# Differential attention: the two maps combined by one ratio per query without GpSimd, scores in 64-row tiles, o in two PSUM banks

## The diff under test

GpSimd leaves the attention. The combined map is exp1 + ratio * exp2 with ratio = lambda * z1 / z2, one number for each query, and the factor 1/z1 goes into the squares and into the normalisation of o. The zero-padded copy of the queries is gone: the scores of a map are a matmul over 64 rows of the array, map 0 on rows 0 to 63 and map 1 on rows 64 to 127, issued in turns. `scores(i)` waits for both exponentials of step i-1. The output of a head alternates between PSUM banks 6 and 7, and its transposes go back into the same bank. ScalarE copies the transposed map of step i-1 (before: of step i-2) after the exponentials of step i; the squares, the normalisation and the mix of a head come later by some steps.

```diff
@@ -49,7 +49,7 @@
 SECOND = ["q", "k", "v", "gate_s", "gk", "gv", "gq", "gate_g", "ms0", "w_branch_sb_2", "ms1", "mg0", "w_branch_gdn_2", "mg1"]
 RING2 = 4
 
-CLEARED = {"cs": 1, "qscale": 3, "qz": 5, "fill": 6, "xg": 9, "stage": 10, "wab": 11, "qs": 13, "state": 16}
+CLEARED = {"cs": 1, "qscale": 3, "fill": 4, "xg": 7, "stage": 8, "wab": 9, "qs": 11, "state": 14}
 BROADCAST = {"lambda": 1, "gt1": 3, "ffn": 11, "rbias": 12, "postb": 13}
 
 def from_where(**counts):
@@ -204,7 +204,7 @@
         xc = at(4096, NT + NC, D)
         fT = at(4096, H, S)
         fcs = at(6144, NT, H, 2 * P)
-        qz = at(4096, H, 2, S)
+        qT = at(4096, H, S)
         kT = at(8192, H, NKEY)
         hT = at(11264, KD, S)
         hcT = at(15360, KD, CTX)
@@ -244,13 +244,14 @@
         rstd = col(78, 6)
         nmax = col(84, 2)
         zsum = col(110, 4)
-        rz = col(88, 2)
+        ratio = col(88)
         lam = col(90)
         lams = col(92, 2)
         lame = col(94, 2)
-        oss = col(96, 4)
-        oln = col(100, 4)
-        orstd = col(104, 4)
+        oss = col(294, 8).rearrange("p (z q) -> p z q", z=2)
+        oln = col(302, 8).rearrange("p (z q) -> p z q", z=2)
+        orstd = col(310, 8).rearrange("p (z q) -> p z q", z=2)
+        rz = col(318, 32).rearrange("p (z q m) -> p z q m", z=H, m=2)
         gsub = col(108)
         gsub8 = col(109)
         mhc = modc.rearrange("p q (j m) -> p j q m", j=4)
@@ -449,14 +450,17 @@
                 act.wait_ge(sem("o_mm"), i)
             nc.scalar.copy(prT.rearrange("p a b -> p (a b)"), banks(4, NKEY)).then_inc(sem("prT"), 1)
 
+        def act_squares(act, h, qs_):
+
+            act.wait_ge(sem("o_mm"), NT * (h + 1))
+            for q in qs_:
+                act_link(act, nc.scalar.activation(oh[:, 0:P], ps[:, 6 + h % 2, q * P:(q + 1) * P], ACT.Square,
+                                     scale=rz[:, h, q, 0:1], accum_out=oss[:, h % 2, q:q + 1]))
+
         def act_subln(act, h):
 
-            act.wait_ge(sem("o_mm"), NT * (h + 1))
-            for q in range(NT):
-                act_link(act, nc.scalar.activation(oh[:, 0:P], ps[:, 6, q * P:(q + 1) * P], ACT.Square,
-                                     accum_out=oss[:, q:q + 1]))
-            act_link(act, nc.scalar.activation(oln, oss, ACT.Ln, scale=1.0 / P, bias=eps))
-            nc.scalar.activation(orstd, oln, ACT.Exp, scale=-0.5).then_inc(sem("rms"), 1)
+            act_link(act, nc.scalar.activation(oln[:, h % 2, :], oss[:, h % 2, :], ACT.Ln, scale=1.0 / P, bias=eps))
+            nc.scalar.activation(orstd[:, h % 2, :], oln[:, h % 2, :], ACT.Exp, scale=-0.5).then_inc(sem("rms"), 1)
 
         @block_.sync
         def _(sp):
@@ -513,18 +517,8 @@
             pool.wait_ge(sem("tables_in"), 144)
             nc.gpsimd.partition_broadcast(lamb.rearrange("p a b -> p (a b)"), lamv[0:1].rearrange("p a b -> p (a b)"), P).then_inc(sem("broadcast"), 1)
 
-            pool.wait_ge(sem("mixf_mm"), H)
-            for m in range(2):
-                o = HD * (1 - m)
-                nc.gpsimd.memset(qz[o:o + HD, :, m, :], 0.0).then_inc(sem("cleared"), 1)
-
-            for i in range(H * NT):
-                pool.wait_ge(sem("pr_scales"), i + 1)
-                e1 = ex[:, i % 2, 1, :]
-                nc.gpsimd.tensor_scalar(e1, e1, rz[:, 1:2], None, ALU.mult).then_inc(sem("map1_scaled"), 1)
-
             pool.wait_ge(sem("mod_rows"), 2)
-            pool.wait_ge(sem("rotary_q"), 2 * H + H)
+            pool.wait_ge(sem("rotary_q"), 2 * H)
             for n in range(2):
                 nc.gpsimd.partition_broadcast(gt1b[:, n * 512:n * 512 + 512], modr[32 * n:32 * n + 1, 1, :], P).then_inc(sem("broadcast"), 1)
                 pool.wait_ge(sem("broadcast"), n + 2)
@@ -763,12 +757,17 @@
                             act.wait_ge(sem("pr_turned"), i - 1)
                         nc.scalar.activation(ex[:, i % 2, m, :], banks(2 * m, NKEY), ACT.Exp, bias=nmax[:, m:m + 1],
                                              accum_out=zsum[:, 2 * (i % 2) + m:2 * (i % 2) + m + 1]).then_inc(sem("exps"), 1)
-                    if q == 2 and h >= 1:
-                        act_subln(act, h - 1)
-                    if i >= 2:
-                        act_prT(act, i - 2)
-            act_prT(act, H * NT - 2)
+                    if i >= 1:
+                        act_prT(act, i - 1)
+                    if i >= 7 and i % 4 == 3:
+                        act_squares(act, i // 4 - 1, (0, 1))
+                    if i >= 8 and i % 4 == 0:
+                        act_squares(act, i // 4 - 2, (2, 3))
+                        act_subln(act, i // 4 - 2)
             act_prT(act, H * NT - 1)
+            act_squares(act, H - 2, (2, 3))
+            act_subln(act, H - 2)
+            act_squares(act, H - 1, range(NT))
             act_subln(act, H - 1)
 
             act.wait_ge(sem("mixa"), H)
@@ -1084,7 +1083,7 @@
                 pe.wait_ge(sem("qraw"), n + 1)
                 pe.wait_ge(sem("mixf"), 3 * H)
                 if n >= 2:
-                    pe.wait_ge(sem("rotary_q"), {True: 2 * (n - 1), False: 2 * H + n - 1 - H}[n - 1 <= H])
+                    pe.wait_ge(sem("rotary_q"), n - 1)
                 pe.matmul(bank(2 + n % 2), ROT, qraw[:, n % 2, :], start=True, stop=True).then_inc(sem("rotary_mm"), 1)
 
             for n in range(2 * H):
@@ -1108,18 +1107,19 @@
                     rotate(n - 1)
             rotate(2 * H - 1)
 
-            pe.wait_ge(sem("rotary_q"), 3 * H)
-            pe.wait_ge(sem("cleared"), CLEARED["qz"])
+            pe.wait_ge(sem("rotary_q"), 2 * H)
             pe.wait_ge(sem("kc"), H)
 
             def scores(i):
                 h, q = divmod(i, NT)
-                for m in range(2):
-                    if i >= 1:
-                        pe.wait_ge(sem("exps"), 2 * (i - 1) + m + 1)
-                    lq = qz[:, h, m, q * P:(q + 1) * P]
-                    pe.matmul(bank(2 * m), lq, kT[:, h, 0:512], start=True, stop=True)
-                    pe.matmul(bank(2 * m + 1, NKEY - 512), lq, kT[:, h, 512:NKEY], start=True, stop=True).then_inc(sem("scores"), 1)
+                if i >= 1:
+                    pe.wait_ge(sem("exps"), 2 * i)
+                for z, keys in enumerate((slice(0, 512), slice(512, NKEY))):
+                    for m in range(2):
+                        o = slice(HD * m, HD * (m + 1))
+                        mm = pe.matmul(bank(2 * m + z, keys.stop - keys.start), qT[o, h, q * P:(q + 1) * P], kT[o, h, keys], start=True, stop=True)
+                        if z:
+                            mm.then_inc(sem("scores"), 1)
 
             def weigh(i):
                 h, q = divmod(i, NT)
@@ -1133,19 +1133,17 @@
             def attend(i):
                 h, q = divmod(i, NT)
                 pe.wait_ge(sem("prT"), i + 1)
-                if q == 0 and h >= 1:
-                    pe.wait_ge(sem("o_normed"), NT * h)
+                if q == 0 and h >= 2:
+                    pe.wait_ge(sem("mixa"), h - 1)
                 for k in range(KT):
-                    mm = pe.matmul(ps[:, 6, q * P:(q + 1) * P], prT[:, k, :], v[:, k, h * P:(h + 1) * P],
+                    mm = pe.matmul(ps[:, 6 + h % 2, q * P:(q + 1) * P], prT[:, k, :], v[:, k, h * P:(h + 1) * P],
                                    start=k == 0, stop=k == KT - 1)
                 mm.then_inc(sem("o_mm"), 1)
 
             def turn_o(h):
-                if h >= 1:
-                    pe.wait_ge(sem("mixa"), h)
+                pe.wait_ge(sem("o_normed"), NT * (h + 1))
                 for q in range(NT):
-                    pe.wait_ge(sem("o_normed"), NT * h + q + 1)
-                    mm = pe.transpose(ps[:, 7, q * P:(q + 1) * P], oz(q), IDENT)
+                    mm = pe.transpose(ps[:, 6 + h % 2, q * P:(q + 1) * P], oz(q), IDENT)
                 mm.then_inc(sem("o_turned"), 1)
 
             pe.wait_ge(sem("mod_rows"), 3)
@@ -1157,9 +1155,10 @@
                 weigh(i)
                 if i >= 1:
                     attend(i - 1)
-                if i % NT == 2 and i > NT:
-                    turn_o(i // NT - 1)
+                if i >= 8 and i % 4 == 0:
+                    turn_o(i // 4 - 2)
             attend(H * NT - 1)
+            turn_o(H - 2)
             turn_o(H - 1)
             def route(q):
 
@@ -1622,15 +1621,9 @@
                 nc.vector.tensor_tensor(qcos, qraw[:, n % 2, :], rope[:, 0, :], ALU.mult).then_inc(sem("qcos"), 1)
                 dve.wait_ge(sem("rotary_mm"), n + 1)
                 link(nc.vector.tensor_tensor(bank(2 + n % 2), bank(2 + n % 2), rope[:, 1, :], ALU.mult))
-                if n < H:
-                    for m in range(2):
-                        o = slice(HD * m, HD * (m + 1))
-                        last = nc.vector.tensor_tensor(qz[o, n, m, :], ps[o, 2 + n % 2, :], qcos[o, :], ALU.add)
-                        last.then_inc(sem("rotary_q"), 1)
-                else:
```

(33 more changed lines are left out.)

## The program it belongs to

```python
def diff_attention(q, k, v, lam, g_subln, lambda_init):
    ...
    def block(qi):
        s = jnp.einsum('bqhmd,bkhmd->bhmqk', qi, k, preferred_element_type=jnp.float32) * scale
        p = jax.nn.softmax(s, axis=-1)
        a = p[:, :, 0] - lam * p[:, :, 1]
        return jnp.einsum('bhqk,bkhv->bqhv', a.astype(v.dtype), v)

    o = lax.map(block, qb)
    ...
    o = rms_norm(o, g_subln) * (1.0 - lambda_init)
    return o.reshape(b, n, ATTN_WIDTH)
```

## Where the time went without the edit

| what | value |
|---|---|
| time before, median of 3 runs | 1698.82 us (1698.57 to 1703.46) |
| span of the profiled execution | 1695.8 us |
| first scores (L1121) to first product of the projection (L1189) | 248.58 to 355.57 us |
| VectorE's maxima of step 2 begin; those of step 15 begin | 261.44; about 335.9 us |
| mean of one row maximum (L1643), combine (L1656), mix of a head (L1670) | 952, 1019, 746 ns |
| mean of one scaling on GpSimd (L524) | 2204 ns |
| TensorE granted clock, 300 to 340 us | 1.00 |
| TensorE idle before the scores of step 0; granted clock at 249 to 251 us | 2.72 us; 0.55 |

### Profiler output for the unedited kernel

How to read it: one execution, slowest core, us unless ns; L and a number is a source line. 1 busy time by engine, 2 the same in 40 slices (tenths; PEclk the granted TensorE clock), 3 DMA queues, 4 the chain that set the end, 5 groups by cost and what they waited for, 6 DMA issues and landing times.

```text
span 1695.8 us, 16411 instructions
## 1 busy us (share of the span) xinstructions
PE 1418.9 (84%) x6423; PEld 783.9 (46%) x6423; DVE 610.0 (36%) x913; ACT 262.2 (15%) x553; POOL 204.8 (12%) x286
## 2 busy tenths in 40 slices
PE   0899997889188777878787848999999899999998
PEld 0445455545154344444343424445444467875443
DVE  0300225623332223223232233126777456332731
ACT  2110004512000000000000012123233422211001
POOL 0000003330221111111111111000001022200000
PEclk9999999999589989899989878999999999999999
DMA  9764320002179999999999954211111100102101
GB/s 358 265 223 182 141 77 23 1 9 97 70 266 396 393 394 394 393 393 391 394 392 396 388 223 138 99 49 50 50 50 50 50 1 1 51 1 100 50 9 41
DMA packets 132837, 298.76 MB, mean 176 GB/s; under 512 B 10909, under 2 KB 11605, under 8 KB 132150
## 3 DMA queue, kind: packets, MB, share of 16 engines
q1 hardware_dynamic: 118368, 274.74, 43.4%
q0 software_dynamic: 6368, 12.81, 2.1%
q10 hardware_dynamic: 8054, 10.58, 1.8%
HBM read 294.35 MB, written 13.18 MB: 181 GB/s over the span
## 4 chain that ended last, share of the span: by engine, by line
PE 56%; DMA 22%; DVE 11%; issue 3%; ACT 3%; POOL 3%; SPq 1%; POOLq 0%; DVEq 0%; ACTq 0%
DMA ring<-in_w_up 19%; PE ps L1284 9%; PE ps L1211 8%; PE ps L1189 3%; PE ps L1549 3%; PE ps L1289 3%; PE ps L1099 3%; PE ps L1065 2%; PE ps L1384 2%; POOL arena L524 2%; DMA ring<-in_w_ada 2%; PE ps L1043 2%; DVE arena L1879 2%; PE ps L1521 1%; PE ps L1335 1%
## 5 line engine op out<-in xcount | busy, mean ns | idle before, releaser
L1211 PE MATMUL ps<-ring,arena 128*64 128x256 f32 x2048 | 270.8, 431 | 81.3 <-DMA ring<-in_w_up 80.5
L1211 PEld LDWEIGHTS ps<-ring,arena 128*64 128x64 f32 x2048 | 170.9, 156 | 193.8 <-issue 141.9
L1284 PE MATMUL ps<-arena,ring 128*128 128x512 f32 x512 | 224.3, 595 | 1.6 <-ACT arena L851 1.6
L1284 PEld LDWEIGHTS ps<-arena,ring 128*128 128x128 f32 x512 | 97.8, 191 | 124.8 <-issue 122.8
L1223 PE MATMUL ps<-ring,arena 128*64 128x512 f32 x512 | 116.9, 597 | 25.3 <-issue 25.3
L822 ACT ACTIVATE arena<-ps 128x256 f32<-128x256 f32 x32 | 12.3, 385 | 527.9 <-PE ps L1211 527.9
L1789 DVE TENSOR_SCALAR arena<-arena 128x256 f32<-128x256 f32 x32 | 9.4, 295 | 230.8 <-ACT arena L822 230.8
L583 POOL DMA_INDIRECT experts_results<-arena x34 | 34.3, 1008 | 421.5 <-DVE arena L1804 420.9
L1223 PEld LDWEIGHTS ps<-ring,arena 128*64 128x64 f32 x512 | 40.4, 136 | 81.2 <-issue 81.2
L1879 DVE RECIPROCAL arena<-arena 128x512 f32<-128x512 f32 x20 | 67.1, 3353 | 0.7
L1804 DVE TENSOR_TENSOR arena<-ps,arena 128x512 f32<-128x512 f32 x32 | 22.1, 692 | 122.9 <-PE ps L1223 122.9
(11 more groups left out here) (351 smaller groups left out, 1853.5 us busy)
## 6 DMA issues: line engine op xcount, KB each, us to landing
ring<-in_w_gate SPq DMA_DIRECT2D x32, 2048.0 KB, 20.0
ring<-in_w_up SPq DMA_DIRECT2D x32, 2048.0 KB, 22.9
ring<-in_w_down SPq DMA_DIRECT2D x32, 2048.0 KB, 20.5
ring<-in_w_in SPq DMA_DIRECT2D x16, 2048.0 KB, 8.3
ring<-in_w_ada SPq DMA_DIRECT2D x12, 2048.0 KB, 17.0
ring<-in_w_out SPq DMA_DIRECT2D x4, 2048.0 KB, 8.5
arena<-experts_results POOLq DMA_DIRECT2D x4, 1024.0 KB, 8.0
arena<-in_x ACTq DMA_DIRECT2D x2, 1024.0 KB, 15.5
```

The source lines that it names most:

```text
L1211: mm = pe.matmul(ps[64 * c:64 * c + 64, b, 0:256], xeT[:, u, k % 4, 64 * (k // 4):64 * (k // 4) + 64], w[:, k, 256 * c:256 * c + 256], sta ...
L1284: mm = pe.matmul(bank(b), w[:, k, c * P:(c + 1) * P], h3T[:, k, :], start=k == 0, stop=k == KD - 1)
```

## Measured

Change in run time: +2.0%.

The changed kernel takes 1733.95 us (median of 4 runs, 1730.75 to 1739.72) against 1699.57 us for the kernel before (median of 4): a ratio of 1.0200, 95% interval 1.0175 to 1.0224. That is 34.4 us slower. The span of the profiled execution is 1733.5 us.

The account below looks back on a forecast made before the run. No engine full; attention is a loop of waits. Thirteen 6.4 us steps make 83 us, squares 4, mix 2: 89 against 74.5; tail 2 less, so 13 slower; clock adds 6: 1718 us, range 1702 to 1742.

Parts of the forecast that it names:

- The chain closes: Attention step: the early copy makes scores, transposes, attend, copy and two exponentials follow in turn, 6.4 us against 5.47.
- The scores shrink: Attention scores on TensorE: overlapping 64-row tiles shorten them from 2.81 us to 1.5 us.
- GpSimd's 2.2 us scaling goes: Attention step: the change takes GpSimd's 2.2 us scaling out of the loop of waits.
- a kernel whose copies do not hold up the exponentials: Strongest way to the other side: maxima and exponentials alone set a 4.7 us step, time 1684 us; faster had chance 0.1.
- The sum of the chain: Attention from the third scores on: thirteen steps 83 us, squares 4, mix waits 2, together 89 against 74.5.
- The clock: TensorE in the attention: idling 2.8 us in each step lowers its clock; 6 us added for some slow steps.
- The tail: End of the attention: saves the last two scalings but keeps a serial chain, 2 us less.

## Review

### Why the prediction was right, and one term too small

The forecast was 1718 us, 19 us slower than before; measured were 1733.95 us, 34.4 us slower, inside the range of 1702 to 1742.

**The main cause.** The change moves ScalarE's copy of the transposed map one step earlier. The copy reuses a single buffer, so it waits for the product with the values of the step before, which TensorE runs after the next scores and transposes; those scores wait for the exponentials ahead of the copy, and the next exponentials stand behind it. So TensorE and ScalarE take turns, and hardly any of their work overlaps. Two losses come of it over the 13 steps from the scores of the third step to those of the last: the longer chain, 14.2 us at full clock (88.7 against 74.5), and 20.7 us of products that ran at the lower clock after TensorE's idle stretch. With the copy put back alone, everything else of the change kept, the kernel took 1689.16 us; with the early copy alone put into the kernel before, that one took 1717.04 us instead of the 1700.02 us that it took beside these runs.

**The chain closes: right.** A step of 6.4 us was forecast from durations of the kernel before; 6.42 us was measured in the steps at full clock that had no squares of a head (the sums for its normalisation) in them. Within that sum the transposes were put 0.2 us too low (0.6 forecast, 0.81 measured), and the copy and the hops together 0.2 us too high (1.0 forecast; 0.81 measured, as the next exponentials begin 0.69 us after the copy does), so the close fit is in part luck.

**The scores shrink: right.** 2.81 us fell to 1.56 us (1.5 forecast) as the two 64-row tiles overlap. The Trainium skill, "TensorE: Matmul & The Clock Gate", section "Measured speedup vs the span model", has four row tiles of 32 rows at 3.07 times the speed. The trace agrees in kind: two tiles of 64 rows were 1.8 times as fast (2.81 / 1.56) as two products on a zero-padded operand.

**GpSimd's 2.2 us scaling goes: right, and worth nothing here.** It was on the chain before; after, the chain runs through TensorE and ScalarE, and in plain steps the maxima and the combine on VectorE have time to spare. Its gain and that of the shorter scores show only once the copy is late again: a step of 4.56 us, and a kernel 10.9 us faster than the one before (1700.02 less 1689.16). For a kernel whose copies do not hold up the exponentials the forecast had named 4.7 us and 1684 us.

**The sum of the chain: right.** From the scores of the third of the 16 steps to those of the last, 89 us was forecast without the clock, against 74.5 before (there taken from maxima to maxima). Measured were 109.4 us, of which 20.7 us are the excess of slow products over their sizes at full clock (1.56 us for the scores of a step, 0.81 for its transposes, 1.35 for its product with the values), added up over the pieces of the chain of waits: 12.1 in scores, 4.5 in transposes, 4.1 in products with the values. That leaves 88.7 us: 13 steps of 6.42 us and 5.2 us for the squares and the waits of a head, 6 forecast.

**The clock: the step that missed, in size.** The forecast gave 6 us for "some slow steps"; it was 20.7 us. The idle stretch in each step was forecast (2.8 us; 2.72 in plain steps, up to 4.13 with squares); what was too low is how much of the work after it runs at the lower clock. Of the scores of these 13 steps 9 ran slow, most of them near 2.93 us. The granted clock was 0.78 over this stretch, a mix of its two levels of 1.2 and 2.4 GHz. The Trainium skill, same page, section "HAM oscillation — how this bites in real kernels", describes a loop in which each wait lowers the clock for the work after it; the trace shows that here in 9 turns of 13. With the idle stretch filled with spare products, all waits kept, the kernel took 1720.05 us, 13.9 us less, while a plain step still took 6.42 us. So clock and chain are two losses, and the chain causes both.

**The tail: near.** 2 us less were forecast; from the maxima of the last step to the projection it took 19.3 us after against 19.7 before, 0.4 less.

### What to carry to other kernels

When a step is moved earlier in one engine's stream, follow what it waits for around the whole loop: if that lies behind work which waits for the same engine's previous items, two engines begin to take turns, and what the change saves elsewhere no longer counts. One step more of lag between producer and consumer cost no time here and kept the loop open: that order alone was worth 44.8 us (1733.95 less 1689.16). And where the profile before shows the clock low after a wait like the one that a change brings into every turn, price it for most turns and not for a few: here it was 9 of 13.

### What had not been expected of the hardware

The same idle time did not always have the same effect. Six scores of the changed kernel had 2.72 us of idling in front of them (after the first step): three took 1.56 us, at full clock, and three 2.78 to 2.93 us. Over all its steps from the third on, 6.4 to 10.7 us long, the mean granted clock was 0.78. With the early copy in the kernel before, 1.84 us of idling in a step of 6.67 us left the granted clock at 1.00 from 280 to 300 us; but after a step that had waited 1.52 us more for VectorE, the next products ran at 0.50 (305 to 307 us). With the idle stretch filled, scores behind 1.89 us of idling still took 2.81 us once. With the copy put back, 0.86 us in a step of 4.56 us left the clock at 1.00. What decides between the levels is not shown by these runs.
